# Expert layers of a two-block network: gate and up weights in one 16 KB-a-partition transfer, and a new rule for the context's places

## What was changed

A DRAM row of `moe_gu` now holds both halves of an expert's gate and up weights, and one transfer brings it: 2 MB, 16 KB in each partition. Twelve of the 20 places are joined into six pairs that only take these transfers; the other eight single places take all else (down weights, router, shared expert). A pair is refilled when all that it held has been used, and TensorE waits once an expert, at k 0, for all of its gate and up weights. The weights of the four fixed experts are sent as gate and up of both blocks, then down of both; in block 2 the four experts are sent in two groups of two, each with its down weights; later blocks send all gate and up, then all down. The context data go to place 11 and pair 24 (places 9 and 10); in layer 1, these take no gate and up weights of the last block and no down weights of the last three. The matmuls are the same, and in the same order.

```diff
--- before.py
+++ after.py
@@ -366,7 +366,12 @@
         own_at = lo - 1152
         w_own = [cst[:, own_at + 2048 * i:own_at + 2048 * i + 2048] for i in range(3)]
 
+        PAIRS = {20: (0, 1), 21: (2, 3), 22: (4, 5), 23: (6, 7), 24: (9, 10), 25: (14, 15)}
+
         def place(s):
+            if s in PAIRS:
+                return (wbuf[:, 0:2, :], wbuf[:, 2:4, :], wbuf[:, 4:6, :], slab[:, 7:9, :], slab[:, 1:3, :],
+                        cst[:, own_at:own_at + 4096].rearrange("p (a b) -> p a b", a=2))[s - 20].rearrange("p a b -> p (a b)")
             return wbuf[:, s, :] if s < 6 else (S(7, 2048), S(8, 2048), flat(wP[:, :, :]), S(1, 2048), S(2, 2048), misc,
                                                 hma[:, 2, :], hma[:, 0, :], w_own[0], w_own[1], wbuf[:, 6, :], w_own[2],
                                                 flat(xT[:, :, :]), wbuf[:, 7, :])[s - 6]
@@ -1595,27 +1600,41 @@
             if 15 in parts:
                 t.then_inc(*P.up(*key, 0))
 
-        CTX_PLACES, ctx_after = (11, 9), {}
+        CTX_PLACES, ctx_after = (11, 24), {}
 
         def moe_sp(e, l, own, opening):
 
-            out_of = [slots.ids[(slots.i + i) % NS] for i in range(NS)]
-            opening = [(out_of[s[1]] if isinstance(s, tuple) else s, *x) for s, *x in opening]
-            rt, gate, up = ("m_rt", l), ("m_shg", l), ("m_shu", l)
-            filled, freed = [rt, gate], [rt, gate]
-            for q, (p0, n, _) in enumerate(BLOCKS):
+            opening = [(s, *(x or [("used", slots.held.get(y)) for y in PAIRS[s]])) for s, *x in opening]
+            rt, up = ("m_rt", l), ("m_shu", l)
+            shared_gate = ("m_shg", l)
+
+            def pieces(q, part):
+                return [("m_w", l, BLOCKS[q][0] + x, part) for x in range(BLOCKS[q][1])]
+
+            filled, freed = [rt, shared_gate], [rt, shared_gate]
+            for q in range(NB):
                 if q == UP_AT:
                     filled.append(up)
-                filled += [("m_w", l, p0 + x, part) for part in (0, 4, "d") for x in range(n)]
-                freed += [("m_w", l, p0 + x, part) for part in (0, 4) for x in range(n)]
+                if q == 0:
+                    filled += pieces(0, "g") + pieces(1, "g") + pieces(0, "d") + pieces(1, "d")
+                elif q == 2:
+                    filled += pieces(q, "g")[0:2] + pieces(q, "d")[0:2] + pieces(q, "g")[2:4] + pieces(q, "d")[2:4]
+                elif q > 2:
+                    filled += pieces(q, "g") + pieces(q, "d")
+                freed += pieces(q, "g")
                 if q == 1:
                     freed.append("stream")
                 if q == UP_AT + 1:
                     freed += [up, None]
-                freed += [("m_w", l, p0 + x, "d") for x in range(n)]
-            ready, at, turn = [s for s, *_ in own] + [s for s, *_ in opening], {None: 13, "stream": 18}, iter(freed)
+                freed += pieces(q, "d")
+            ready = [s for s, *_ in own] + [s for s, *_ in opening]
+            at, turns = {None: 13, "stream": 18}, {}
+            for wide in (False, True):
+                turns[wide] = [s for s in ready if (s in PAIRS) == wide], iter([key for key in freed if (
+                    key is not None and key[-1] == "g") == wide])
             for key in filled:
-                last = l == 1 and key[0] == "m_w" and key[2] >= BLOCKS[-1][0]
+                last = l == 1 and key[0] == "m_w" and key[2] >= BLOCKS[-3 if key[-1] == "d" else -1][0]
+                ready, turn = turns[key[-1] == "g"]
                 while key not in at:
                     if not ready:
                         ready.append(at[next(turn)])
@@ -1637,8 +1656,17 @@
                         e.wait_ge(*on(*x))
                 e.dma_start(place(s)[:, 0:src.shape[1]], src).then_inc(*Q.arrive(f"w{s}", key))
 
+            def send(q, part, rows_of, some_of=slice(0, 4)):
+                src = A["moe_d"][l] if part == "d" else A["moe_gu"][l]
+                for key, r in zip(pieces(q, part)[some_of], rows_of[some_of]):
+                    fill(key, src[r, :])
+
             fill(("m_rt", l), A["router"][l])
             fill(("m_shg", l), A["sh_gu"][l, 0])
+            known = [[bass.ds(128 * x, 128) for x in range(2 * q, 2 * q + 2)] for q in range(2)]
+            for part in ("g", "d"):
+                for q in range(2):
+                    send(q, part, known[q])
             for q, (p0, n, rows) in enumerate(BLOCKS):
                 if q == NB - 1 and l == 1:
                     e.wait_ge(*on("used", ctx_after[CTX_PLACES[0]]))
@@ -1652,15 +1680,17 @@
                     e.dma_start(flat(m_shd[j % 2]), A["sh_d"][l, j]).then_inc(*Q.arrive(f"shd{j % 2}", ("m_shd", l, j)))
                 if p0 == FIXED:
                     e.wait_ge(*on("m_ord", l))
-                rows_of = []
-                for part in (0, 4, "d"):
-                    for x in range(n):
-                        if part == 0:
-                            v = 128 * (p0 + x) if p0 < FIXED else \
-                                e.value_load(order[0:1, p0 + x:p0 + x + 1], min_val=0, max_val=128 * (NE - 1))
-                            rows_of.append(bass.ds(0 if ev.dry else v, 128))
-                        src = A["moe_d"][l] if part == "d" else A["moe_gu"][l, part // 4]
-                        fill(("m_w", l, p0 + x, part), src[rows_of[x], :])
+                if q > 1:
+                    rows_of = []
+                    for x in range(p0, p0 + n):
+                        v = e.value_load(order[0:1, x:x + 1], min_val=0, max_val=128 * (NE - 1))
+                        rows_of.append(bass.ds(0 if ev.dry else v, 128))
+                    for some_of in (slice(0, 2), slice(2, n)) if q == 2 else (slice(0, n),):
+                        send(q, "g", rows_of, some_of)
+                        send(q, "d", rows_of, some_of)
+            for p, both in PAIRS.items():
+                for x in both:
+                    slots.held[x] = slots.held[p]
             slots.ids, slots.i = list(range(NS)), 0
             over(e, l, over_sp, Q)
 
@@ -1766,7 +1796,6 @@
                 p = fill_bank(e, ("m_gu", l, q), ("m_hh", l, q))
                 e.wait_ge(*on("m_xl", l, q, 0))
                 for k in range(8):
-                    k0 = k // 4 * 4
                     if k == 4:
                         e.wait_ge(*on("m_xl", l, q, 1))
                         if q == NB - 1 and l == 1:
@@ -1775,15 +1804,16 @@
                             scatter_pe(e, l, q - 1, 0)
                             scatter_pe(e, l, q - 1, 1)
                     for i, x in enumerate(es):
-                        u = unit(("m_w", l, x, k0), 4, 512)
+                        key = ("m_w", l, x, "g")
+                        u = unit(key, 8, 512)
                         if k == 4 and i > l and q == NB - 1:
                             warm_next(e, cst, 512, 1)
-                        if k == k0:
-                            e.wait_ge(*on("landed", ("m_w", l, x, k0)))
-                        t = mm(e, p[at[i], :], m_xl[q % 2][:, k, at[i]], u[:, k - k0, :], k == 0, k == 7, True)
-                        if k % 4 == 3:
-                            t.then_inc(*P.up("m_gu", l, q, k0, i))
-                            P.also("used", ("m_w", l, x, k0))
+                        if k == 0:
+                            e.wait_ge(*on("landed", key))
+                        t = mm(e, p[at[i], :], m_xl[q % 2][:, k, at[i]], u[:, k, :], k == 0, k == 7, True)
+                        if k == 7:
+                            t.then_inc(*P.up("m_gu", l, q, i))
+                            P.also("used", key)
                 P.also("m_gu", l, q, 1)
                 if UP_AT <= q < UP_AT + 2:
                     m = q - UP_AT
@@ -2004,7 +2034,7 @@
                 if x > 1:
                     e.wait_ge(*on(L + "o_y", x - 2))
                 for w in range(3):
-                    src = A["moe_d"][l] if w == 2 else A["moe_gu"][l, w]
+                    src = A["moe_d"][l] if w == 2 else A["moe_gu"][l][:, 2048 * w:2048 * w + 2048]
                     e.dma_start(wbuf[:, (x % 2) * 3 + w, :], src[bass.ds(0 if ev.dry else row, 128), :]).then_inc(*Q.arrive(f"{L}o_w{x % 2}", (L, "over", x)))
 
         def over_pe(e, L, l):
@@ -3523,15 +3553,13 @@
         def sp_program(e):
             start_sp(e)
             even_sp(e)
-            moe_sp(e, 0, ((19, None), (15, ("g_mix", 1)), (17, ("g_mix", 1)), (10, ("g_mix", 1))),
-                   ((14, ("g_mix", 1), ("e_sc", 7)), (6, ("e_sc", 7)), (9, ("e_mx", 3)), (7, ("g_mix", 1)), (("out", 0), None), (("out", 1), None),
-                    (4, ("ada_sum", 7, 7)), (5, ("ada_sum", 7, 7)), (8, ("ada_sum", 7, 7)), (11, ("ada_sum", 7, 7)),
-                    (("out", 2), None), (("out", 3), None), (12, ("ada_col", 7)), (16, ("e_sc", 7))))
+            moe_sp(e, 0, ((19, None), (17, ("g_mix", 1)), (16, ("e_sc", 7))),
```

(11 more changed lines are left out.)

## The program it belongs to

```python
D_MODEL, SEQ, N_EXPERTS, TOP_K, D_EXPERT = 1024, 256, 64, 6, 256

# per layer, per expert e; w_gate, w_up: (1024, 256), w_down: (256, 1024), all fp32
scores = jax.nn.sigmoid(x @ router_w)            # 64 scores a token, 6 experts chosen
h = jax.nn.silu(x_e @ w_gate[e]) * (x_e @ w_up[e])   # x_e: the tokens that chose e
y_e = h @ w_down[e]                              # scattered back with the token's weight
y = sum over the chosen experts + shared expert
```

## The kernel as it stood

| | |
|---|---|
| median of 3 runs | 1732.11 us (1729.21 to 1733.6) |
| the profiled execution | 1734.28 us; span 1732.5 us |
| TensorE matmul busy | 1667.0 us, 96% of the span |
| VectorE / ScalarE / GpSimd busy | 757.6 / 334.7 / 45.7 us |
| DMA | 576.85 MB, mean 333 GB/s over the span |
| chain that ended last | TensorE 65%, DMA 15%, SyncE's queue 12%, VectorE 3% |
| TensorE waits for gate and up weights (in_moe_gu) | 29.2 us |

### Profiler output for the unedited kernel

How to read it: one execution, slowest core, us unless ns; L and a number is a source line. 1 busy time by engine, 2 the same in 40 slices (tenths; PEclk the granted TensorE clock), 3 DMA queues, 4 the chain that set the end, 5 groups by cost and what they waited for, 6 DMA issues and landing times.

```text
span 1732.5 us, 24690 instructions
## 1 busy us (share of the span) xinstructions
PE 1667.0 (96%) x9909; PEld 1025.9 (59%) x9909; DVE 757.6 (44%) x1488; ACT 334.7 (19%) x755; POOL 45.7 (3%) x86
## 2 busy tenths in 40 slices
PE   7999999999999999999999999999999999999998
PEld 3876644554444447888956445544444487778884
DVE  1658432222221215996773222221222457746864
ACT  1111400100000003561232001000000234321221
POOL 0100000000000000010000000000000000000000
PEclk9999999999999999999999999999999999999999
DMA  9978799999999998896358999999999886224421
GB/s 400 373 276 350 323 425 424 424 424 424 425 424 425 425 425 323 304 371 261 143 218 355 422 424 424 424 425 424 424 425 415 367 329 232 119 97 146 146 80 50
DMA packets 82091, 576.85 MB, mean 333 GB/s; under 512 B 9132, under 2 KB 11436, under 8 KB 12848
## 3 DMA queue, kind: packets, MB, share of 16 engines
q1 hardware_dynamic: 70992, 494.74, 69.4%
q0 software_dynamic: 10976, 80.43, 11.9%
HBM read 574.08 MB, written 1.06 MB: 332 GB/s over the span
## 4 chain that ended last, share of the span: by engine, by line
PE 65%; DMA 15%; SPq 12%; DVE 3%; ACT 2%; issue 2%; DVEq 0%; ACTq 0%
PE ps L340 62%; SPq L1638 10%; DMA slab<-in_moe_gu 9%; DMA cst<-in_moe_gu 3%; DMA wbuf<-in_moe_gu 2%; PE ps L344 2%; DMA wbuf<-in_ev_in 1%; ACT slab L347 1%; SPq L1660 1%; DVE hma L567 1%; PE ps L465 0%; SPq L1652 0%; DVE gds L788 0%; DMA wbuf<-in_ada 0%; SPq L633 0%
## 5 line engine op out<-in xcount | busy, mean ns | idle before, releaser
L340 PE MATMUL ps<-slab 128*128 128x128 f32 (+4 forms) x3672 | 564.1, 343 | 12.2 <-DMA slab<-in_moe_gu 7.9
L340 PEld LDWEIGHTS ps<-slab 128*128 128x128 f32 (+2 forms) x3672 | 353.4, 166 | 190.4 <-issue 166.5
L340 PE MATMUL ps<-hma,wbuf 128*128 128x256 f32 (+2 forms) x1584 | 352.1, 382 | 2.7 <-DVE hma L352 1.6
L340 PEld LDWEIGHTS ps<-hma,wbuf 128*128 128x128 f32 (+1 forms) x1584 | 292.7, 192 | 50.8 <-issue 9.4
L340 PE MATMUL ps<-wbuf,slab 128*32 128x512 f32 (+2 forms) x1048 | 298.7, 611 | 8.6 <-DMA wbuf<-in_moe_gu 8.6
L347 ACT ACTIVATE slab<-ps 128x256 f32<-128x256 f32 (+5 forms) x126 | 54.3, 439 | 845.8 <-PE ps L340 837.6
L340 PEld LDWEIGHTS ps<-wbuf,slab 128*32 128x32 f32 (+2 forms) x1048 | 91.2, 135 | 146.2 <-issue 129.4
L1906 DVE TENSOR_TENSOR slab<-ps,slab 128x256 f32<-128x256 f32 x44 | 18.7, 424 | 363.3 <-ACT slab L347 363.3
L567 DVE SCALAR_TENSOR_TENSOR hma<-wbuf,cs,hma 128x1024 f32<-128x1024 f32 x102 | 130.8, 1282 | 17.5 <-DMA wbuf<-in_ada 13.6
L340 PE MATMUL ps<-cst,slab 128*32 128x512 f32 (+5 forms) x532 | 127.8, 509 | 8.1 <-DMA cst<-in_moe_gu 8.0
L340 PE MATMUL ps<-hma,slab 128*32 128x512 f32 (+1 forms) x264 | 127.6, 625 | 5.9 <-DMA hma<-in_moe_gu 4.3
(11 more groups left out here) (296 smaller groups left out, 1437.5 us busy)
## 6 DMA issues: line engine op xcount, KB each, us to landing
wbuf<-in_moe_gu SPq DMA_DIRECT2D x121, 1024.0 KB, 22.1
wbuf<-in_ada POOLq DMA_DIRECT2D x60, 1024.0 KB, 7.0
slab<-in_moe_gu SPq DMA_DIRECT2D x45, 1024.0 KB, 25.3
cst<-in_moe_gu SPq DMA_DIRECT2D x41, 1024.0 KB, 24.0
wbuf<-in_moe_d SPq DMA_DIRECT2D x39, 1024.0 KB, 26.6
slab<-in_moe_d SPq DMA_DIRECT2D x35, 1024.0 KB, 25.3
hma<-in_moe_gu SPq DMA_DIRECT2D x31, 1024.0 KB, 24.2
wbuf<-in_od_in SPq DMA_DIRECT2D x30, 1024.0 KB, 5.4
```

The costliest lines, as they stand in the source:

```text
L340: return e.matmul(o, lhsT, rhs, start=start, stop=stop, skip_group_check=skip)
```

## Forecast, written ahead of the run

Both expert layers were taken as bound by the weight stream at 424 GB/s, with only time ahead of it or behind its last bytes adding. +9 + 6 + 5 - 5 - 1 = +14 us gave 1746 us, range 1732 to 1757.

## On the chip

Run time went up by 1.4%.

The changed kernel takes 1756.1 us (median of 4, 1754.79 to 1756.49) against 1730.89 us before (median of 4, 1729.21 to 1733.6): the ratio is 1.0139, with a 95% interval of 1.0124 to 1.0155. It is 25 us slower. The profiled execution after took 1755.92 us, its span is 1754.1 us.

A forecast was written before the change was run, and what follows sets the result against it.

The forecast's parts named there:

- two terms for the ends of the layers: Last expert block of each layer: TensorE's work moves behind the last weights, +9 us in layer 1, +6 us in layer 0.
- The end of layer 1: Last block, layer 1: TensorE waits at k 0 until 1363.5 us, so its remaining work starts some 9 us later.
- The end of layer 0: Last block, layer 0: same order without the context's part, a little behind its weights; about +6 us, an estimate.
- The queue that runs empty early in the layers: Start of each layer: pairs come free only at block 2's last k, queue empty; 2.5 us lost each, +5 us.
- Faster streaming of 16 KB rows: Weight stream: longer rows may run at 428 against 424 GB/s, 0.6% of 880 us, -5 us.
- the forecast's +5 and -5: Both expert layers: +5 us for the queue empty at their starts, -5 us for faster streaming of 16 KB rows.
- The context's places: Context data load: its wait for a place goes, -1 us.
- The strongest way to the other side: Expert layers: stream 2% faster on those bytes (-12 us), queue never empties, layer 0's tail hidden; about 1727 us; faster 0.15.

## Looking back

### Why the kernel became slower, and how the prediction fared

**The main cause** is the wait of the last expert block. When gate and up weights come in one 2 MB transfer an expert, TensorE stands at k 0 of the last block (the first of the eight k steps of its gate and up product) until the last of the four transfers has landed, and only then does its products of k 0 to 3, the context's step and the scatter, all of which ran before while second halves were landing. The kernel before with only this wait moved to k 0 took 1754.09 us, 23.5 us more than unchanged; the changed kernel with the weights of the last blocks alone sent as two 8 KB halves again took 1737.32 us, 18.8 us less. The whole change measured +25 us.

**The direction and the mechanism were forecast, the time was 10 us off.** The prediction was 1746 us, with a range of 1732 to 1757; 1756.1 us lies only 0.9 us inside its upper bound, and the change of +25 us is far from the +14 us of the sum. Its two terms for the ends of the layers, +15 us together, were mis-sized: they measured +23 us. Its terms, one by one (a layer is taken from the same step of TensorE's chain at its start to the 0.83 us ahead of the last block's down product, and cut at the landing of its last gate and up weights):

- *The end of layer 1, forecast +9 us.* From the last landing it is 1396.75 - 1375.66 = 21.1 us after. Before, TensorE never waited for the last second half. With its last block made to wait for all weights, that kernel shows the landing 447.0 us after the layer's first step, and by this (916.69 + 447.0 = 1363.7 us) it was 1373.32 - 1363.7 = 9.6 us. So +11.5 us. The last second half lands 10.1 us behind the last first half (1363.7 - 1353.6). The forecast's own figures, 1363.5 and 1353.6, give 9.9 us, which it put down as some 9. The rest is TensorE's clock, which the forecast left out: after waits of 2.89 and 3.82 us the products of k 0 to 3 took 4.95 us (1375.66 to 1380.61) and not 3.5.
- *The end of layer 0, forecast +6 us: this step was mis-sized most.* After it is 664.91 - 645.30 = 19.6 us, before 654.76 - (201.54 + 445.1) = 8.1 us: +11.5 us, nearly double. The forecast took layer 0 as layer 1 without the context's 3.7 us, and TensorE as a little behind its weights, with no figure for that. But before, TensorE in layer 0 began its k 4 to 7 products at 643.67 us, expert by expert as second halves landed and with warm-up matmuls between them, 3.0 us ahead of the last landing at 646.6. That lead is lost as well: 4.9 us of products, 3.6 us of scatter and 3.0 us of lead are 11.5 us.
- *The queue that runs empty early in the layers, forecast +2.5 us each.* It came where it was forecast, in layer 1 at 967.9 to 974.9 us, until pairs of places came free as block 2's last k steps ended: windows of 210 GB/s (layer 0) and of 311 and 292 GB/s (layer 1) against 430 make 2.6 and 3.0 us.
- *Faster streaming of 16 KB rows, forecast 0.6% or -5 us.* The steady windows show 428 against 425 and 424 GB/s, 0.7 and 0.9%, an estimated 3 us a layer over the 370 us behind its first 75 or 77. The gain is real in the stream, but the starts of the layers took it back: there the stream averaged 402 and 403 GB/s against 419 and 423, an estimated 3.0 and 3.6 us. The last landing comes 445.4 and 447.9 us after the layer's first step, against 445.1 and 447.0. So the forecast's +5 and -5 did cancel, up to 1.2 us.
- *The context's places, forecast -1 us.* SyncE's wait of 19.3 us ahead of the context's load is gone from the list of SyncE's waits. Its worth was not measured by itself.

TensorE at the end of layer 0, before: the scatter and the first products of k 4; the last second half lands at 646.6.

```profile
640.04 3.70 PE L340 MATMUL ps<-slab 128*128 128x512 f32 x8
643.67 1.04 PE L340 MATMUL ps<-wP,slab 128*32 128x512 f32 x2
```

and after, from the last landing on:

```profile
645.30 1.06 PE L340 MATMUL ps<-wbuf,slab 128*32 128x512 f32 x1 [3.87 <-DMA wbuf<-in_moe_gu]
...
650.20 3.70 PE L340 MATMUL ps<-slab 128*128 128x512 f32 x8
653.83 1.04 PE L340 MATMUL ps<-cst,slab 128*32 128x512 f32 x2
```

The tails' 11.5 + 11.5, the landings' 0.3 + 0.9 and 0.9 between the layers are 25.1 us from the first step of layer 0 to the end of layer 1.

The strongest way to the other side, a stream 2% faster whose queue never empties while layer 0's tail stays hidden, failed in all three of its conditions: the stream gained 0.7 to 0.9%, the queue ran empty for 2.6 and 3.0 us, and layer 0's end grew by 11.5 us. The rival that the pairs of places themselves carry the whole loss is out too: with halves in every block but the pairs kept, the kernel took 1738.75 us. Some 8 us over the kernel before are left there, and in that run they are weights that land 3.4 and 3.9 us later in the two layers.

The Trainium skill states both sides of this trade in "Perfetto Trace Analysis", section DMA Optimizations: larger transfers use the memory's bandwidth better, and splitting them may let some work start sooner. The first is worth 0.7 to 0.9% here, from 8 to 16 KB a partition, and the second 18.8 us in the last blocks. The Trainium skill's "DMA: Bandwidth & Descriptors", section Bandwidth, puts the ceiling of the DMA engines' fabric at about 436 GB/s and its 16 MB measurement at 425; the 425 GB/s of this trace before the change agree, and by that ceiling no row length could have lifted the stream by more than 3%, an estimate from the page's figure.

What stays open is the 7 us that remain with halves in the last blocks alone. They are 4.1 us in layer 0 and 2.8 us in layer 1. The trace points at the last block of four experts but one, which still waits for whole weights and ends its gate and up product 4.7 and 4.2 us late. Halves in that block and the last one only were not tried, and halves in every block gave no less time, as the weights then landed later.

### What to carry to other kernels

When a stage is bound by a stream, look at what stands behind its last bytes before making transfers larger: a coarser transfer moves the start of the last block's work to the end of the stream, and all that was hidden under the second halves comes into the open. Where long transfers stay, split the last block's (here worth 18.8 us), or put work that doesn't need the weights (here the scatter and the context's step, worth 14.2 us) ahead of the wait. No arrangement tried here with long transfers was faster than the kernel before: the best took 1737.32 us against 1730.64. Where a coarse piece also holds a place until its last use, check at the start of the stage, where places are scarce, that the queue doesn't run dry.

### What the hardware showed beyond the forecast

TensorE's clock is lower in and behind the waits that the change lengthened, and the first matmuls behind the last landing pay for it. Windows of the kernel after, layer 1 (the number before the DMA share is the granted clock):

```profile
1365.00:1370.00 5.00, 2.89 (x14) 0.58 (x10) 1.46 (x3) 0.00 (x0) 0.00 (x0) 1.00 1.00 424
1370.00:1375.00 5.00, 1.06 (x2) 0.14 (x2) 0.00 (x0) 0.00 (x0) 0.00 (x0) 0.67 0.97 411
1375.00:1380.00 5.00, 4.34 (x25) 1.12 (x26) 0.00 (x0) 0.00 (x0) 0.00 (x0) 0.65 1.02 429
```

The granted clock averages 0.67 and 0.65, a mix of its two levels of 1.2 and 2.4 GHz; the steps from 1375.66 to 1378.2 us are 0.85 us apart, the next is 0.57 and those behind it are 0.43. In layer 1 the products of k 0 to 3 took 4.95 us so, against 3.5 us at the higher level. In the kernel before with only the wait moved to k 0, the clock had come back by the last landing in layer 1 (granted 1.00 from 1375 to 1380 us; the products took 3.5 us, 1375.64 to 1379.17) but not in layer 0 (granted 0.50 from 645 to 650 us; 5.6 us, 646.60 to 652.19). So this part of the loss differs by 2 us between two layers that lose it to the same moved wait.
